# Two loops instead of one for the modulation sums beside the MLP: the context's row for 16 of 48 tiles

### What is the reference?

```python
# first block, for each of two layers
mod = (cond @ ada_w[l] + ada_b[l])[:, None, :]
shift_m, scale_m, gate_m, shift_f, scale_f, gate_f = jnp.split(mod, 6, axis=-1)
...
h = rms_norm(x, norm_mlp_g[l]) * (1.0 + scale_f) + shift_f
x = x + gate_f * (jnp.square(jax.nn.relu(h @ w_mlp_up[l])) @ w_mlp_down[l])
```

### Which lines change?

VectorE's loop over six groups is split in two. The first runs two groups (16 tiles, the shift and scale of the mixer's norm) with all conditions of the layer; the second runs the other four with the first condition alone. In the first layer, which has one condition, both loops do the same arithmetic. In the second block, the bias is added to the context's first 16 columns only.

```diff
+    BOTH = 2
...
-        def side_sums(dve, step, g, m):
+        def side_sums(dve, step, g, m, conds):
...
-            for c, cond in enumerate(side.conds):
+            for c, cond in enumerate(conds):
                 to = tile
-                if c + 1 < len(side.conds):
+                if c + 1 < len(conds):
                     to = side.product[:, :]
                 step(dve.tensor_tensor_reduce(to, tile, cond, 1.0, 0.0, ALU.mult, ALU.add,
                                               accum_out=side.sums[:, c, m:m + 1]))
             dve.sem_inc(side_used, 1)
             if m == KB - 1:
-                for c in range(len(side.conds)):
+                for c in range(len(conds)):
                     step(dve.tensor_copy(side.out[:, bass.ds(g * KB, KB), c], side.sums[:, c, :]))
...
-            def adds(g, summing=False):
+            def adds(g, conds=()):
...
-                    if summing:
-                        side_sums(dve, step, g, m)
+                    if conds:
+                        side_sums(dve, step, g, m, conds)
...
-            with dve.Fori(0, GROUPS - 2) as g:
+            with dve.Fori(0, BOTH) as g:
                 low_coef(g)
                 scales(g + 1, True, g)
-                adds(g, True)
+                adds(g, side.conds)
+                step.again()
+            with dve.Fori(BOTH, GROUPS - 2) as g:
+                low_coef(g)
+                scales(g + 1, True, g)
+                adds(g, side.conds[:1])
                 step.again()
...
-            for c in range(2):
-                step(dve.tensor_tensor(M.mod[:, :, c], M.mod[:, :, c], cols("ada_b"), ALU.add))
+            for c, n in ((0, 6 * KB), (1, 2 * KB)):
+                step(dve.tensor_tensor(M.mod[:, 0:n, c], M.mod[:, 0:n, c], cols("ada_b")[:, 0:n], ALU.add))
```

### Where does the old version spend its time?

One profiled execution on the slowest core, in us unless ns is written; L12 is line 12 of the kernel. 1 busy time (PEld: TensorE's weight loads), 2 busy tenths in 40 slices (PEclk: granted clock), 3 DMA queues, 4 the chain that ended last, 5 costly groups with the idle time before them and its releaser, 6 DMA issues. The chain is left out here.

```text
span 4455.9 us, 52480 instructions
## 1 busy us (share of the span) xinstructions
PE 3667.2 (82%) x17647; PEld 3039.5 (68%) x17647; DVE 2714.8 (61%) x5515; ACT 1487.4 (33%) x2569; POOL 463.4 (10%) x456
## 2 busy tenths in 40 slices
PE   0688899699958889968887978954466999999999
PEld 0566777588746677757665836743356999999998
DVE  6566524377556552437775565469995666667676
ACT  1344434232234443422222343321233333333332
POOL 0000000101000000011001200221001222222222
PEclk9899999899989999989988988976798999999999
DMA  7211122245121112224431200020158777777775
GB/s 297 76 50 39 43 71 85 95 179 198 66 77 47 42 43 67 84 89 172 155 123 59 70 5 5 29 70 17 49 142 289 268 278 290 263 272 284 264 285 206
DMA packets 259644, 583.87 MB, mean 131 GB/s; under 512 B 116080, under 2 KB 135280, under 8 KB 256880
## 3 DMA queue, kind: packets, MB, share of 16 engines
q1 hardware_dynamic: 208320, 395.09, 25.3%
q0 software_dynamic: 51120, 186.14, 12.0%
HBM read 551.55 MB, written 29.62 MB: 130 GB/s over the span
## 5 line engine op out<-in xcount | busy, mean ns | idle before, releaser
L313 PE MATMUL ps<-mix_w,mix_h 128*128 128x384 f32 (+1 forms) x2304 | 535.4, 382 | 93.8 <-DVE mix_w L726 74.2
L2819 PE MATMUL ps<-peer_h,peer_u 128*128 128x384 f32 x3072 | 559.8, 337 | 37.8 <-DVE peer_u L2917 28.8
L2819 PEld LDWEIGHTS ps<-peer_h,peer_u 128*128 128x128 f32 x3072 | 542.6, 189 | 48.0 <-DVE peer_u L2917 29.0
L313 PEld LDWEIGHTS ps<-mix_w,mix_h 128*128 128x128 f32 x2304 | 422.5, 195 | 197.7 <-DVE mix_w L726 82.0
L2830 PE MATMUL ps<-peer_v,peer_coef 128*128 128x512 f32 x2304 | 547.8, 391 | 0.0
L2830 PEld LDWEIGHTS ps<-peer_v,peer_coef 128*128 128x128 f32 x2304 | 430.6, 188 | 85.3
L1084 PE MATMUL ps<-mix_h,mlp_u 128*128 128x512 f32 x1536 | 367.7, 401 | 122.9 <-DVEq L1180 122.8
L1084 PEld LDWEIGHTS ps<-mix_h,mlp_u 128*128 128x128 f32 x1536 | 298.3, 195 | 191.2 <-DVEq L1180 127.9
L1095 PE MATMUL ps<-mlp_coef,mlp_v 128*128 128x512 f32 x1536 | 354.3, 392 | 19.5 <-DVEq L1191 19.5
L726 DVE TENSOR_TENSOR mix_w<-mix_raw,mix_w 128x1024 fp32r<-128x1024 f32 (+1 forms) x164 | 185.4, 1145 | 278.5 <-ACT mix_w L526 277.6
L1095 PEld LDWEIGHTS ps<-mlp_coef,mlp_v 128*128 128x128 f32 x1536 | 290.5, 189 | 81.0 <-DVEq L1191 20.3
(11 more groups left out here) (506 smaller groups left out, 5948.1 us busy)
## 6 DMA issues: line engine op xcount, KB each, us to landing
peer_raw_u<-in_u_tiles SPq DMA_DIRECT2D x128, 512.0 KB
peer_raw_v<-in_v_tiles SPq DMA_DIRECT2D x128, 512.0 KB, 14.8
mlp_tiles<-in_w_ada POOLq DMA_DIRECT2D x96, 512.0 KB, 4.4
mix_raw<-in_w_rest SPq DMA_DIRECT2D x68, 512.0 KB, 3.6
mlp_raw_u<-in_w_up SPq DMA_DIRECT2D x64, 512.0 KB, 9.2
mlp_raw_v<-in_w_down SPq DMA_DIRECT2D x16, 2048.0 KB, 8.1
set_ring<-in_w_ada SPq DMA_DIRECT2D x48, 512.0 KB, 8.6
mix_raw<-in_w_a SPq DMA_DIRECT2D x48, 512.0 KB, 4.0
```

The source lines that it names most:

```text
L313: last = pe.matmul(proj(u, n_cols), M.H[:, x, k, b * P:(b + 1) * P], V.w[:, y, i % SLOTS_W, k % 2 * n_cols:(k % 2 + 1) * n_cols], start=k ...
L2819: last = pe.matmul(bank(M.ps, 6 + t % 2, DENSE), Q.u[:, x, t % 4, k * P:(k + 1) * P], Q.h[:, y, k, 0:DENSE], start=k + n == 0, stop=k == K ...
```

### How fast was the old version?

| | |
|---|---|
| median time of three runs | 4464.96 us |
| the profiled execution's own time, and its span | 4457.59 us, 4455.9 us |
| TensorE, VectorE, ScalarE busy over the span | 82%, 61%, 33% |
| first layer's MLP, 931 to 1149 us: TensorE busy, VectorE busy, granted clock | 218.00, 157.07 us, 1.00 |
| second layer's MLP, 2060 to 2334 us: TensorE busy, VectorE busy, granted clock | 228.54, 207.20 us, 0.91 |
| traffic in these two stretches | 182 and 144 GB/s |
| VectorE between the old loop's last copy and the next remainder, first and second layer | 0.30 and 0.67 us idle |

### What happened to the run time?

The kernel now needs 0.94% less time.

| | before | after |
|---|---|---|
| median, four runs each | 4465.28 us | 4422.67 us (4415.46 to 4430.04) |
| ratio, 95% interval | | 0.9906 (0.9885 to 0.9928) |
| span of the profiled execution, its mean granted clock | 4455.9 us, 0.932 | 4417.0 us, 0.936 |

The account below looks back on a forecast made before the run. The prediction took VectorE in the second layer's MLP as the bound. Four groups at 11.5 us give 46 us, or 45 by the mean of five groups, with tenths lost to the second loop: 4420 us, between 4413 and 4428.

Parts of the forecast that it names:

- VectorE's chain bounds this stage and no other limit comes up behind it: Second layer's MLP: VectorE delays TensorE's second up-matmul half 9.06 us; four groups should fall from 54.99 to 43.52 us.
- a product less is worth more than its own time in the gap: Second layer's MLP, each changed group: 11.5 us gained, some 9.1 from the wait and 2 from the clock.
- What a group gives: Each of four second-layer MLP groups gives 11.5 us, 46 in all; the mean of five groups gives 45.
- the second loop costs only tenths: VectorE's second loop costs some tenths of a microsecond at its entry in each layer; shorter bias addition saves less.
- The strongest objection: Second loop's code stalls TensorE 6 us in each of eight passes, losing 48 us: about 4468 us; slower had chance 0.02.
- the product taken away, 9.8 us, covers the gap of 9.06: Second layer's MLP: removing 8 x 1.226 = 9.8 us of VectorE a group exceeds TensorE's 9.06 us wait.

### Why was the prediction right, and where its sizes were off?

**The main cause.** In four of the six groups of the second layer's MLP the change takes eight products of 1.226 us each off VectorE, just where TensorE waited for VectorE. With these products put back, and all else as changed, the kernel took 4461.07 us, as before the change (ratio 1.0001, 0.9991 to 1.0011); without them it took 4422.67 us.

**That VectorE's chain bounds this stage and no other limit comes up behind it: right.** The prediction read this from a gap of 9.06 us on TensorE in each group, ended by VectorE, and from the first layer, whose one product a tile leaves no gap. After the change the four groups run at 43.5 us each (174.18 / 4), as the first layer's did. Leaving the product out in the other two groups as well took 23.3 us more off.

How busy VectorE is does not tell the time. In the windows from 2160 to 2290 us it was busy for 99.70 of 130 us before the change and 93.61 after. With two products more in each of eight groups, put behind the last tile, it was busy for 94.57 us, and the kernel took 27.5 us longer than the changed one; with the same products put ahead of a square for which VectorE idled 1.5 us it was busy for 100.83 us, and the kernel took 4421.73 us, no longer than the changed one. What counts is the chain from the last down matmul to the remainder (the low part of the up weights) that TensorE needs. The Trainium skill, Perfetto Trace Analysis, Identifying the Most-Contended Engine, has the engine of the highest occupancy optimized first, with TensorE judged by its weight loads and not by its matmuls. By that it is VectorE in the window before the change (99.70 us against 83.78 us of weight loads), and the trace agrees; with the two products behind the last tile it would be TensorE (94.57 against 100.33), though VectorE ends the gaps there. The Trainium skill, Perfetto Trace Analysis, Optimization Strategy, asks what blocks execution in the gaps of the engine that is to be sped up, and for TensorE the trace agrees: each gap of some 9 us names VectorE.

**That a product less is worth more than its own time in the gap: right, and the clock is the reason.** The prediction added 2 us a group for the clock. Windows of the kernel before, just behind a gap (length, busy time of TensorE, weight loads, VectorE, ScalarE and GpSimd, granted clock, DMA share, GB/s):

```profile
2124.50:2125.50 1.00, 1.00 (x4) 0.81 (x3) 0.78 (x2) 0.00 (x0) 0.00 (x0) 0.50 0.00 0
2125.50:2126.50 1.00, 1.00 (x3) 0.76 (x3) 0.78 (x2) 0.00 (x0) 0.00 (x0) 0.50 0.00 0
2127.50:2128.50 1.00, 1.00 (x6) 0.83 (x5) 0.88 (x1) 0.00 (x0) 0.00 (x0) 0.99 0.00 0
```

TensorE had stood idle for 9.06 us and restarted at the lower level (0.50, 1.2 GHz); the block of 48 took 13.09 us for 11.04. After the change the granted clock from 2160 to 2334 us is 1.00. The Trainium skill, TensorE: Matmul & The Clock Gate, What's actually happening, puts it as "the default state is throttled, and activity releases the throttle"; the rows agree.

**What a group gives: 0.2 to 0.4 us too large.** The prediction took 11.5 us a group from the first two gaps, or 11.3 from the mean of five groups, and forecast 4420 us, 45 us of gain. The four groups on which the change acts gave 218.57 - 174.18 = 44.4 us, 11.1 each. The 11.5 came from the costliest group: its 48 matmuls behind the gap took 13.29 us and the next gap 9.06, where the four groups had 13.00 and 9.00 us on average. The stage as a whole gave 43.1 us: in the profiled execution of after, the two gaps that stayed and the one ahead of the last down matmuls were together 0.54 us longer, and a new one of 0.44 us stood in its first group. The difference from there to the 42.6 us of the medians, or to the 39.6 us against the 19 further runs of the kernel before, is within the spread of the runs.

**That the second loop costs only tenths: right in total, but not at its entry alone.** In the first layer, where nothing else changes, the block of 96 takes 22.06 to 22.14 us instead of 21.92 in all four of the second loop's passes, 0.7 us together. In the third of these passes VectorE comes to its first coefficient remainder after 0.65 us of idle time instead of 0.50, and to its first square after 0.35 instead of 0.24. Why these waits grew is not shown. The strongest objection, that the new loop's code would stall TensorE by 6 us in each pass, did not come true.

**That the product taken away, 9.8 us, covers the gap of 9.06: right, but with nothing to spare.** The 0.7 us left over in this sum is no reserve. After the change VectorE's last addition waits for TensorE (0.47 us, ended by a down matmul), and the chain behind it ends just when TensorE wants it. The same block and the remainder that it needs, in the first layer, before the change and after it:

```profile
1058.81 21.92 PE L1084 MATMUL ps<-mix_h,mlp_u 128*128 128x512 f32 x96
1068.11 1.23 DVE L1179 TENSOR_TENSOR mlp_u<-mlp_raw_u,mlp_u 128x1024 fp32r<-128x1024 f32 x1 [0.22 <-DVE mlp_act L1198]
...
1057.59 22.09 PE L1085 MATMUL ps<-mix_h,mlp_u 128*128 128x512 f32 x96
1067.14 1.23 DVE L1180 TENSOR_TENSOR mlp_u<-mlp_raw_u,mlp_u 128x1024 fp32r<-128x1024 f32 x1 [0.22 <-DVE mlp_act L1199]
```

The remainder is done 10.53 us after the block's start before, and the block takes 21.92 us; it is done after 10.78 us in the changed kernel, and the block takes 22.09. In the second layer it is done after 10.65 us, and the block takes 21.95. So some tenth of a microsecond later already costs time there. The prediction gave no such margin; that the product would suffice it had from the first layer's pace. Two products put back behind the last tile, 2.5 us, opened gaps of 2.4 us in six of eight passes and of some 1.5 us in the other two.

### What carries over to other kernels?

Where one engine's gap repeats in every pass, follow the chain that ends it back to the last thing that the waiting engine itself did: only work inside that chain counts, and the same instruction placed in an idle stretch of its engine was free here. Work out how much the chain has to spare after the change: where it is a tenth of a microsecond, the next instruction put there is paid in full, and here the clock came on top. Where the same loop already runs elsewhere without the work in question, its pace is the best estimate of the pace after.

### What did the runs show of the hardware that was not expected?

A short gap cost nearly as much clock as a long one. In the kernel with two products more behind the last tile, TensorE's next 48 matmuls took 12.60 to 12.80 us behind the six gaps of 2.36 to 2.41 us, 1.6 to 1.8 us over 11.04; behind gaps of 9.05 us in the kernel before they took 12.96 to 13.04 us. Behind the two gaps of 1.54 and 1.56 us they took 11.18. Windows of the kernel with the two products, after a gap of 2.38 us and after one of 1.56 us (columns as in the windows above):

```profile
2191.20:2192.20 1.00, 1.00 (x3) 0.80 (x4) 0.98 (x1) 0.70 (x1) 0.00 (x0) 0.60 0.00 0
2192.20:2193.20 1.00, 1.00 (x4) 0.81 (x3) 0.78 (x2) 0.00 (x0) 0.00 (x0) 0.50 0.00 0
2193.20:2194.20 1.00, 1.00 (x4) 0.71 (x4) 0.78 (x2) 0.00 (x0) 0.00 (x0) 0.50 0.00 0
...
2333.80:2335.00 1.20, 1.20 (x5) 1.02 (x6) 1.19 (x1) 1.09 (x2) 0.00 (x0) 1.00 0.00 0
2335.00:2338.00 3.00, 3.00 (x15) 2.45 (x14) 2.56 (x4) 0.24 (x1) 0.00 (x0) 1.00 0.00 0
```

After the gap of 2.38 us the clock was at its lower level within the first microsecond; after the one of 1.56 us it stayed at the upper. Both of the shorter gaps stand in the last pass of the loop, so these runs do not separate a gap's length from its place. In that kernel 17.4 us of gaps brought 10.4 us of slower matmuls with them.
